# Splitting the first input transfer of a hybrid attention and retention layer in two halves, with two warm-up products fewer

## The diff under test

The columns of k tile 0 in `first` are put in another order: gains, the first 256 tokens, the weights, the last 256 tokens. The first transfer takes the columns up to and with the weights (588 columns), a second one the rest (256 columns). ScalarE rounds k tile 0 in two halves, each with its own semaphore, and VectorE makes the rest of it in two halves. TensorE waits for the first half ahead of the banks 0 and 1, and for the second ahead of the banks 2 and 3. Seven warm-up products run in place of nine.

```diff
--- before.py
+++ after.py
@@ -66,7 +66,7 @@
 STASHED = 2
 TOPK0 = 6
 ROUNDS = TOPK // 8
-WARM_UP = 9
+WARM_UP = 7
 BY_K = 2
 
 
@@ -119,8 +119,9 @@
 
     x = x[0].reshape(SEQ, KT, P).transpose(2, 1, 0)
     w = w_in[0][:, BASE:BASE + IDX_W].reshape(KT, P, IDX_W).transpose(1, 0, 2)
-    both = np.concatenate([x, w], axis=2).reshape(P, KT * FIRST_ROW)
-    return np.concatenate([norm_gain[0].reshape(KT, P).T, both], axis=1)
+    both = np.concatenate([x, w], axis=2)
+    first = [x[:, 0, 0:SEQ // 2], w[:, 0, :], x[:, 0, SEQ // 2:]]
+    return np.concatenate([norm_gain[0].reshape(KT, P).T] + first + [both[:, 1:, :].reshape(P, (KT - 1) * FIRST_ROW)], axis=1)
 
 
 def unit_source(u, w_in, w_out):
@@ -236,7 +237,9 @@
         gain = first_in[0][:, 0:NORM]
         first_k = [first_in[k // KH][:, lo:lo + FIRST_ROW]
                    for k in range(KT) for lo in [(NORM if k < KH else 0) + (k % KH) * FIRST_ROW]]
-        xT_raw = [t[:, 0:SEQ] for t in first_k]
+        xT_raw = [None] + [t[:, 0:SEQ] for t in first_k[1:]]
+        first_w = [first_k[0][:, SEQ // 2:SEQ // 2 + IDX_W]] + [t[:, SEQ:] for t in first_k[1:KQ * BY_K]]
+        first_x = [first_k[0][:, 0:SEQ // 2], first_k[0][:, SEQ // 2 + IDX_W:]]
         x_rows = [v_ret[:, 0:2, :], v_ret[:, 2:4, :], v_att[:, 0:2, :], v_att[:, 2:4, :]]
         x_rows = [t.rearrange("p a c -> p (a c)") for t in x_rows]
         th = sb("th", [P, CW])
@@ -273,6 +276,7 @@
         tab_early_in, tab_in, fgain_in, left_stored, right_stored = sems(
             "tab_early_in tab_in fgain_in left_stored right_stored")
         first_in_k = [sem(f"first_in_k{k}") for k in range(KQ * BY_K)]
+        first_half_in = sem("first_half_in")
         rows_in = [sem(f"rows_in{m}") for m in range(MT)]
         first_unit_in = [None] * BY_K + [sem(f"first_unit_in{u}") for u in range(BY_K, QS)]
         raw_in = [sem(f"raw_in{i}") for i in range(RAW)]
@@ -280,7 +284,7 @@
 
         warm_up_zero, ident_zero, ident_done, warmed, minus_half_done = sems(
             "warm_up_zero ident_zero ident_done warmed minus_half_done")
-        xhi_done, xlo_done = sems("xhi_done xlo_done")
+        xhi_done, xlo_done, xhi_first, xlo_first = sems("xhi_done xlo_done xhi_first xlo_first")
         whi_first = [sem(f"whi_first{u}") for u in range(BY_K)]
         wlo_first = [sem(f"wlo_first{u}") for u in range(BY_K)]
         sq_act, sq_dve, rstd_done, hrstd_done = sems("sq_act sq_dve rstd_done hrstd_done")
@@ -372,8 +376,9 @@
             def load_rows(m):
                 sp.dma_start(x_rows[m], x[0, m * P:(m + 1) * P, :]).then_inc(rows_in[m], 16)
 
-            cut = NORM + FIRST_ROW
+            cut, end = NORM + SEQ // 2 + IDX_W, NORM + FIRST_ROW
             sp.dma_start(first_in[0][:, 0:cut], first[:, 0:cut]).then_inc(first_in_k[0], 16)
+            sp.dma_start(first_in[0][:, cut:end], first[:, cut:end]).then_inc(first_half_in, 16)
             for k in range(1, KQ * BY_K):
                 sp.dma_start(first_k[k], first[:, NORM + k * FIRST_ROW:NORM + (k + 1) * FIRST_ROW]).then_inc(first_in_k[k], 16)
             for u in range(BY_K, QS):
@@ -420,16 +425,26 @@
             def first_products(u, kk):
 
                 k = KQ * u + kk
-                pe.wait_ge(xhi_done, k + 1)
+                if k:
+                    pe.wait_ge(xhi_done, k + 1)
+                else:
+                    pe.wait_ge(xhi_first, 1)
                 if u < BY_K and kk == 0:
                     pe.wait_ge(whi_first[u], 1)
                 else:
                     pe.wait_ge(whi_done, u + 1)
                 for m in range(MT):
+                    if k == 0 and m == MT // 2:
+                        pe.wait_ge(xhi_done, 1)
                     pe.matmul(z_bank(m)[:, 0:IDX_W], xT_hi[:, k, m * P:(m + 1) * P], split_unit(w_hi, u)[:, kk, :],
                               start=k == 0, stop=False)
-                pe.wait_ge(xlo_done, k + 1)
+                if k:
+                    pe.wait_ge(xlo_done, k + 1)
+                else:
+                    pe.wait_ge(xlo_first, 1)
                 for m in range(MT):
+                    if k == 0 and m == MT // 2:
+                        pe.wait_ge(xlo_done, 1)
                     pe.matmul(z_bank(m)[:, 0:IDX_W], xT_lo[:, k, m * P:(m + 1) * P], split_unit(w_hi, u)[:, kk, :],
                               start=False, stop=False)
                 if u < BY_K and kk == 0:
@@ -705,10 +720,12 @@
 
             act.activation(half_rstd_row[:, 0:1], ident[:, 0:1], ACT.Exp).then_inc(warmed, 1)
             def first_hi(u, kk):
-                act.activation(split_unit(w_hi, u)[:, kk, :], raw_unit(u)[:, kk, :], ACT.Copy).then_inc(whi_done if kk else whi_first[u], 1)
+                act.activation(split_unit(w_hi, u)[:, kk, :], first_w[KQ * u + kk], ACT.Copy).then_inc(whi_done if kk else whi_first[u], 1)
 
             act.wait_ge(first_in_k[0], 16)
-            x_hi(0)
+            act.activation(xT_hi[:, 0, 0:SEQ // 2], first_x[0], ACT.Copy, scale=gain[:, 0:1]).then_inc(xhi_first, 1)
+            act.wait_ge(first_half_in, 16)
+            act.activation(xT_hi[:, 0, SEQ // 2:SEQ], first_x[1], ACT.Copy, scale=gain[:, 0:1]).then_inc(xhi_done, 1)
             for k in range(1, KQ * BY_K):
                 act.wait_ge(first_in_k[k], 16)
                 x_hi(k)
@@ -1094,11 +1111,20 @@
                                   ALU.subtract).then_inc(wlo_done, 1)
 
             dve.memset(th[:, 0:P], 0.0).then_inc(warm_up_zero, 1)
+            def x_lo_part(k, t):
+                raw = xT_raw[k] if k else first_x[t.start // (SEQ // 2)]
+                return dve.scalar_tensor_tensor(out=xT_lo[:, k, t], in0=raw, scalar=gain[:, k:k + 1],
+                                                in1=xT_hi[:, k, t].bitcast(F32), op0=ALU.mult, op1=ALU.subtract)
+
             def x_lo(k):
+                if k == 0:
+                    dve.wait_ge(xhi_first, 1)
+                    x_lo_part(0, slice(0, SEQ // 2)).then_inc(xlo_first, 1)
+                    dve.wait_ge(xhi_done, 1)
+                    x_lo_part(0, slice(SEQ // 2, SEQ)).then_inc(xlo_done, 1)
+                    return
                 dve.wait_ge(xhi_done, k + 1)
-                dve.scalar_tensor_tensor(out=xT_lo[:, k, :], in0=xT_raw[k], scalar=gain[:, k:k + 1],
-                                         in1=xT_hi[:, k, :].bitcast(F32), op0=ALU.mult,
-                                         op1=ALU.subtract).then_inc(xlo_done, 1)
+                x_lo_part(k, slice(0, SEQ)).then_inc(xlo_done, 1)
 
             def square_x(m):
                 dve.wait_ge(rows_in[m], 16)
@@ -1115,11 +1141,11 @@
                     dve.wait_ge(whi_done, u + 1)
                 else:
                     dve.wait_ge(whi_first[u], 1)
-                dve.tensor_tensor(split_unit(w_lo, u)[:, kk, :], raw_unit(u)[:, kk, :],
+                dve.tensor_tensor(split_unit(w_lo, u)[:, kk, :], first_w[KQ * u + kk],
                                   split_unit(w_hi, u)[:, kk, :].bitcast(F32), ALU.subtract).then_inc(wlo_done if kk else wlo_first[u], 1)
 
             dve.wait_ge(first_in_k[0], 16)
-            dve.tensor_copy(split_unit(w_hi, 0)[:, 0, :], raw_unit(0)[:, 0, :]).then_inc(whi_first[0], 1)
+            dve.tensor_copy(split_unit(w_hi, 0)[:, 0, :], first_w[0]).then_inc(whi_first[0], 1)
             for k in range(KQ * BY_K):
                 x_lo(k)
                 first_lo(k // KQ, k % KQ)
```

## The computation

```python
def hybrid_layer(x, g, w_in, w_out):
    z = rms_norm(x, g) @ w_in            # (512, 1024) @ (1024, 3908)
    ...                                  # split in q, k, v, gate; q_idx, k_idx, w_idx; retention
    score = (w_idx * relu(q_idx . k_idx)).sum(heads)   # top 128 causal keys of each query
    a = softmax(q . k over the selected keys) @ v * silu(gate)
    r = rms(retention(q_r, k_r, v_r)) * silu(gate_r)
    return rms_norm(x + concat(a, r) @ w_out, final_gain)
```

## The kernel as it stood

| | before |
|---|---|
| median of 3 runs | 283.64 us (283.19 to 285.06) |
| the profiled execution: its own time, its span | 283.55 us, 281.7 us |
| TensorE busy | 274.4 us, 97% of the span |
| VectorE busy | 201.8 us, 72% |
| ScalarE busy | 157.9 us, 56% |
| granted TensorE clock | 1.00 in each stretch of the first 20 us |
| data moved, 3 to 4 us, 4 to 5 us, 5 to 6 us, 6 to 7 us | 390, 418, 395, 418 GB/s |
| data moved, 7 to 10 us, 10 to 20 us | 422, 371 GB/s |
| transfers of the first 24 us, from issue to landing | k tile 0: 3.4 us; k tiles 1 to 3: 4.5 us (median); weight units: 9.0 us (median) |

### One profiled run, no edit

The page is one execution under the profiler, slowest core; times in us unless marked ns, Lnnn a source line. Parts: engine busy times, 40 slices in busy tenths (PEclk is TensorE's granted clock), DMA queues, the critical chain, the costliest instruction groups (busy, mean ns, idle before and its releaser), DMA issues.

```text
span 281.7 us, 4371 instructions
## 1 busy us (share of the span) xinstructions
PE 274.4 (97%) x1494; PEld 228.6 (81%) x1494; DVE 201.8 (72%) x421; ACT 157.9 (56%) x332; POOL 63.4 (23%) x115
## 2 busy tenths in 40 slices
PE   8999999999999999999999999999999999999992
PEld 8997878888888788787888888788788888788891
DVE  3877879999999997999697663685656733763342
ACT  5876856525545522867568647776675591451231
POOL 1017621142300049767300102103020020000211
PEclk9999999999999999999999999999999999999999
DMA  7999504211422044051304220041110125421223
GB/s 269 411 361 364 153 3 140 80 17 64 149 76 77 0 149 126 26 148 42 110 2 149 74 77 0 5 147 25 58 70 0 48 103 163 174 74 37 77 83 141
DMA packets 13989, 30.10 MB, mean 107 GB/s; under 512 B 1168, under 2 KB 1680, under 8 KB 13968
## 3 DMA queue, kind: packets, MB, share of 16 engines
q1 hardware_dynamic: 13392, 29.04, 31.2%
q10 hardware_dynamic: 576, 0.79, 0.8%
HBM read 27.73 MB, written 2.10 MB: 106 GB/s over the span
## 4 chain that ended last, share of the span: by engine, by line
PE 68%; DVE 25%; issue 3%; ACT 2%; POOLq 0%; DVEq 0%; ACTq 0%
PE bank L491 13%; PE bank L493 12%; PE bank L492 12%; DVE keys L1204 7%; DVE top L1202 7%; DVE w_lo L1093 5%; PE bank L559 4%; PE bank L575 3%; PE bank L487 3%; PE bank L488 3%; PE bank L489 3%; DVE keys L1189 2%; DVE k_stack L1165 2%; PE bank L591 2%; PE bank L590 2%
## 5 line engine op out<-in xcount | busy, mean ns | idle before, releaser
L491 PE MATMUL bank<-w_hi,xT_hi 128*128 128x512 f32 (+1 forms) x264 | 104.3, 395 | 0.2
L493 PE MATMUL bank<-w_hi,xT_lo 128*128 128x512 f32 (+1 forms) x264 | 101.5, 384 | 0.0
L492 PE MATMUL bank<-w_lo,xT_hi 128*128 128x512 f32 (+1 forms) x264 | 101.2, 383 | 0.0
L491 PEld LDWEIGHTS bank<-w_hi,xT_hi 128*128 128x128 f32 x264 | 49.7, 188 | 10.6 <-DVE w_lo L1093 1.2
L493 PEld LDWEIGHTS bank<-w_hi,xT_lo 128*128 128x128 f32 x264 | 49.6, 188 | 10.2
L492 PEld LDWEIGHTS bank<-w_lo,xT_hi 128*128 128x128 f32 x264 | 49.7, 188 | 8.7
L1093 DVE TENSOR_TENSOR w_lo<-w_raw,w_hi 128x1024 fp32r<-128x1024 f32 x36 | 45.3, 1277 | 13.4 <-ACT w_hi L692 13.2
L692 ACT ACTIVATE w_hi<-w_raw 128x1024 fp32r<-128x1024 f32 x36 | 37.7, 1056 | 7.4 <-PE bank L493 5.0
L1202 DVE MAX8 top<-keys 128x8 f32<-128x256 f32 (+2 forms) x48 | 26.8, 559 | 1.3
L1030 POOL TENSOR_TENSOR th<-zt,tab 128x64 f32<-128x64 f32 (+1 forms) x24 | 13.0, 543 | 64.0 <-ACT zt L741 59.6
L1204 DVE MATCH_REPLACE8 keys<-top,keys 128x256 f32<-128x256 f32 (+2 forms) x48 | 26.0, 542 | 0.0
(11 more groups left out here) (156 smaller groups left out, 436.0 us busy)
## 6 DMA issues: line engine op xcount, KB each, us to landing
w_raw<-in_w_in SPq DMA_DIRECT2D x28, 512.0 KB, 3.8
w_raw<-in_w_out SPq DMA_DIRECT2D x8, 512.0 KB, 3.7
retT<-in_x SPq DMA_DIRECT2D x8, 256.0 KB, 3.5
x_h<-in_first SPq DMA_DIRECT2D x2, 836.0 KB, 7.9
out<-x_h SPq DMA_DIRECT2D x4, 320.0 KB, 2.5
mix<-in_first SPq DMA_DIRECT2D x3, 418.0 KB, 4.5
v_ret<-in_x SPq DMA_DIRECT2D x2, 512.0 KB, 11.4
v_att<-in_x SPq DMA_DIRECT2D x2, 512.0 KB, 6.6
```

Of the source, the lines that this page charges most:

```text
L491: pe.matmul(o, xh, hi[:, kk, c0:c0 + w], start=first, stop=False)
L492: pe.matmul(o, xh, lo[:, kk, c0:c0 + w], start=False, stop=False)
L493: mm = pe.matmul(o, xl, hi[:, kk, c0:c0 + w], start=False, stop=last)
```

## Expected

TensorE was taken to bound the start, later transfers to hold it at 23.87 us; -0.5 us at the start, +0.5 us there, plus 0 to 0.2 us made no change, 283.6 us, range 282.9 to 284.3 us.

## Timing with the edit

Change in run time: +0.22%.

The changed kernel takes 284.54 us (median of 22 runs, 283.70 to 285.31), the kernel before in the same sessions 283.71 us (22 runs). The ratio is 1.0022, with a 95% interval of 1.0014 to 1.0031: slower by some 0.6 us (the two medians alone lie 0.83 us apart). The time lies outside the predicted range, which ended at 284.3 us.

What follows compares the result with a forecast made beforehand.

Steps and rivals of the forecast that it cites:

- Its delay of the later landings is 0 to 0.2 us, which would pass through: Transfers behind the first: the added one, 128 more packets and one more issue, lands later ones 0 to 0.2 us later.
- The prediction's own rival: Transfers at the start: the split disturbs them more than thought, giving 284.2 us; no chance of its own stated.
- The first group starts around 4.3 us: TensorE's first real products: brought forward from 4.89 us by about 0.3 us of landing and another 0.3 us of rounding.
- The stream after it gains about 0.5 us: TensorE's products behind the first group: about 0.5 us ahead, as the second half needs its transfer and rounding, near 4.7.
- the weight unit at which the prediction had it end: ScalarE's wait at 21.38 us: TensorE's product at 23.87 waits for this unit's rounding and subtraction, costing the 0.5 us gained.
- nothing of it reaches the end: End of the kernel: -0.5 us at the start and +0.5 us at 23.87 us cancel, so no gain remains.

## Review

### Why the prediction was wrong

**The main cause.** The kernel became some 0.6 us slower (medians 283.71 and 284.54 us, ratio 1.0022) because the first transfer was split. Joining the two transfers again, with all the rest of the change kept, gave 0.9994 of the time before; splitting the transfer, with nothing else changed, gave 1.0019. The second half takes the next place on the issuing queue and so puts off the issue of k tile 1 and of all that follows, from 1.16 to 1.63 us. Between 3 and 7 us the transfers then moved 312 and 368 GB/s instead of 404 and 406, k tile 4 reached ScalarE at 10.40 instead of 9.72 us, the last weight unit of the q projection at 22.00 instead of 21.38 us, and TensorE's product behind it stood at 24.38 instead of 23.87 us.

**"Its delay of the later landings is 0 to 0.2 us, which would pass through": wrong, and the step that failed.** The added transfer was sized by its packets and one issue, with the engines taken to be busy past 3 us, whatever was issued when. Against 0 to 0.2 us the traces show 0.68 us at k tile 4 and 0.62 us at the weight unit, and the time some 0.6 us. The prediction's own rival, a split that disturbs the transfers more and gives 284.2 us, had the size right. The packets are not needed for it: 16 pieces of 32 bytes issued in the same place cost 0.23%, 1.0009 to 1.0036 by ratio, as much as the 128 rows of the half tile. The same pieces cost nothing (0.9995) behind the transfers of the first four k tiles, and nothing (1.0000) on ScalarE's queue, where they do not put off the others. And a wait of 0.84 us in that place, with no transfer at all, cost 0.29% (1.0017 to 1.0041), with 201 GB/s instead of 404 from 3 to 5 us. These four point to the time at which k tile 1 is issued. A wait of 0.33 us in the same place, which cost nothing that can be measured (0.9978 to 1.0009), is the one result that does not fit a loss equal to the delay.

**"The first group starts around 4.3 us": right.** The first half was there at 3.71 us instead of 4.12 (0.3 us expected, 0.41 measured). Rounding half a tile took 0.51 us, not 0.4, against 0.72 for a whole one: halving the columns saved some 30% of the time. The first product ran at 4.28 us instead of 4.89.

**"The stream after it gains about 0.5 us": wrong.** The third group of products of k tile 0 starts at the same time in both kernels. TensorE, before, then the changed kernel:

```profile
6.38 0.76 PE L440 MATMUL bank<-w_lo,xT_hi 128*128 128x324 f32 x4
```

```profile
4.28 1.45 PE L439 MATMUL bank<-w_hi,xT_hi 128*128 128x324 f32 x4
5.52 1.02 PE L448 MATMUL bank<-w_hi,xT_lo 128*128 128x324 f32 x4
6.38 0.75 PE L455 MATMUL bank<-w_lo,xT_hi 128*128 128x324 f32 x4
```

Four products of the changed kernel take 1.45 us, against 0.76 at the full pace, and that used up the 0.61 us. Behind them TensorE waited for k tile 1, whose products began at 7.35 us instead of 6.97. The gain was gone 17 us before the weight unit at which the prediction had it end. That nothing of it reaches the end came out all the same: with one transfer and the halved rounding the first product began at 4.69 us, 0.2 us ahead of before, and the time was 0.9994 (0.9982 to 1.0006) of it.

**The clock at the start: a second cost, and not the cause.** The first record of TensorE's clock at its full level (2.4 GHz; the lower one is 1.2) stands at 4.80 us in the trace of the kernel before, at 6.08 us in that of the changed kernel and at 6.41 us in that of the split alone. TensorE had in all of them worked without a long pause since 1.04 us, and with nine warm-up products put back into the changed kernel the products before 6.1 us were as slow and the ratio stayed at 1.0022. The time of the rise differs from execution to execution, and it costs something. In 78 executions of the kernel before, those with a mean granted clock of 0.995 to 0.997 have a median of 283.96 us (37), those of 0.998 and 0.999 one of 283.58 (23), and those of 0.993 and 0.994 one of 283.49 (18); the grouping was made after the fact. The mean also counts the low clock at the end of an execution, so it marks the time of the rise only roughly. The changed kernel has no more executions of the first kind (9 of 22, against 37 of 78) and is slower in each group: 284.66, 284.52 and 284.10 us. So the clock does not make the difference of the medians, but it does mix into every comparison of two single traces here.

**How the loss reaches the end is shown in part.** In the trace of the changed kernel, and in that with nine warm-up products, the chain that ended last goes through the transfers and the weight unit. In those of the split alone, of the tiny transfer behind k tile 0 and of the wait of 0.84 us it holds only products of TensorE in the first 30 us, slow until 6.4 to 7.3 us, and the late k tile 4 held nothing up. No slower kernel was traced in an execution with an early rise of the clock (by 4.8 us), so that the path there is argued and not shown: TensorE would be ready for the weight unit earlier, and a late landing would hold it.

**Why a later issue lowers the rate stays open.** The kernel before shows a start: k tile 0 was issued at 0.72 us and was there 3.4 us later, with 196 GB/s from 2 to 3 us and 404 only from 3 us on. By the Trainium skill, "DMA: Bandwidth & Descriptors", section "Latency and other measured facts", a transfer issued from SyncE or ScalarE has a first-byte latency of some 600 ns. The first packets of the kernel before start at 1.73 us, 0.63 us after the issue instruction of k tile 0 ends (0.72 + 0.38 us) and 1.01 us after it starts, so the figure agrees if it is counted from the end. Of the 17 packets that began before 2 us 13 took more than 0.3 us (up to 0.98), against 133 ns later, and with the wait of 0.84 us 12 of the 21 that began between 3.5 and 4 us did so again (up to 1.02). In the changed kernel the engines did not run out, though: the first packet of k tile 1 began at 3.14 us (3.24 before), while those of the second half ran until 3.68, and the DMA share was 0.99. There single packets of k tiles 1 to 3 took up to 1.11 us, and nothing here says why.

**How the loss grows with the delay is open too.** 0.33 us of later issue cost nothing that can be measured, 0.47 us some 0.5 to 0.65 us, 0.84 us some 0.8 us. For the last two a loss equal to the delay lies within the intervals; for the first (1.0012) it lies just outside.

### What to carry to other kernels

Each issue on the queue took 0.4 to 0.5 us here, so a small transfer put in second place put off the whole stream behind it, and cost as much as the half tile. Before splitting a first transfer, ask which transfer a later stage will wait for, and price the added piece by what its issue puts off and not by its bytes. A tiny transfer cost nothing on another engine's queue or behind the first four large ones; the half tile itself was not tried there. An earlier first product was worth nothing here, since a wait for data stood behind it. And where a change is worth some tenths of a microsecond, set executions with the same granted clock side by side: two traces of one kernel can differ by as much.

### What the runs showed of the hardware that was not expected

- A transfer of 512 bytes in second place on the queue cost 0.23% of the kernel (some 0.65 us); behind the transfers of k tiles 0 to 3, or on ScalarE's queue, nothing that can be measured.
- Most of the first packets of the first transfer (13 of 17), and over half of those behind an issue gap of 0.84 us (12 of 21), took 0.3 to 1.0 us each, against 0.13 us for a packet of 3.3 KB in the stream.
- ScalarE's rounding took 0.72 us for 512 columns and 0.51 us for 256.
- TensorE's clock rose at 4.2 to 7.3 us in ten traces, after the same start of work at 1.04 us, in the two with seven warm-up products at 5.5 and 6.1 us, in the eight with nine at 4.2 to 7.3 us. Until then products of 324 columns stood some 0.27 us apart, and 0.15 us after.
- The executions of one kernel differ by some 0.4 us with the granted clock: 283.96 us at a mean of 0.995 to 0.997, 283.58 us at 0.998 and more.
